# A sixth seven-product unit in the gate/up halves of an fp32 SwiGLU kernel, with earlier freed slots and another VectorE order

**Profile.** One profiled execution on the slowest core, in us unless ns is written; L12 is line 12 of the kernel. 1 busy time (PEld: TensorE's weight loads), 2 busy tenths in 40 slices (PEclk: granted clock), 3 DMA queues, 4 the chain that ended last, 5 costly groups with the idle time before them and its releaser, 6 DMA issues.

```text
span 1727.3 us, 21170 instructions
## 1 busy us (share of the span) xinstructions
PE 1714.9 (99%) x7708; PEld 1416.2 (82%) x7708; DVE 1470.9 (85%) x1319; ACT 1012.5 (59%) x969; POOL 242.4 (14%) x188
## 2 busy tenths in 40 slices
PE   9999999999999999999999999999999999999998
PEld 7888888888888888888888888888888888888886
DVE  6999999999989888755686558999999999989787
ACT  6665666556656545756654447555666565655454
POOL 4222222222000000000000006222222222000000
PEclk9999999999999999999999999999999999999999
DMA  7788888887767667675565557788878787577665
GB/s 235 233 242 231 234 245 231 239 231 230 232 198 235 208 213 249 184 231 172 170 195 171 198 179 250 225 239 234 234 229 251 227 244 224 200 220 230 207 201 207
DMA packets 150951, 380.26 MB, mean 220 GB/s; under 512 B 12748, under 2 KB 14932, under 8 KB 150100
## 3 DMA queue, kind: packets, MB, share of 16 engines
q1 hardware_dynamic: 134996, 350.33, 61.6%
q0 software_dynamic: 15840, 28.84, 10.7%
q10 hardware_dynamic: 32, 0.01, 0.0%
HBM read 374.94 MB, written 4.19 MB: 219 GB/s over the span
## 4 chain that ended last, share of the span: by engine, by line
PE 93%; DVE 3%; DMA 2%; issue 1%; ACT 1%; POOL 0%; DVEq 0%; SPq 0%; ACTq 0%; POOLq 0%
PE ps L1818 22%; PE ps L1820 22%; PE ps L1819 22%; PE ps L1705 8%; PE ps L1707 8%; PE ps L1706 8%; DMA u_raw<-in_ffn_w_up 1%; PE ps L1813 1%; DVE u_lo L1270 1%; DMA d_raw<-in_ffn_w_down 1%; PE ps L2028 1%; DVE w_lo L1132 0%; PE ps L1747 0%; PE ps L2040 0%; DVE tsum L1285 0%
## 5 line engine op out<-in xcount | busy, mean ns | idle before, releaser
L856 ACT CAST u_hi<-u_raw 128x2048 fp32r<-128x2048 f32 x160 | 306.0, 1913 | 186.4 <-DMA u_raw<-in_ffn_w_up 94.1
L1270 DVE TENSOR_TENSOR u_lo<-u_raw,u_hi 128x2048 fp32r<-128x2048 f32 x142 | 325.2, 2290 | 11.5 <-ACT u_hi L856 1.2
L1132 DVE TENSOR_TENSOR w_lo<-raw,w_hi 128x1024 fp32r<-128x1024 f32 x158 | 198.6, 1264 | 130.6 <-ACT w_hi L744 128.4
L744 ACT CAST w_hi<-raw 128x1024 fp32r<-128x1024 f32 x160 | 166.9, 1051 | 134.6 <-PE ps L1707 111.9
L1021 ACT CAST d_hi<-d_raw 128x2048 fp32r<-128x2048 f32 x80 | 153.0, 1913 | 127.8 <-DMA d_raw<-in_ffn_w_down 66.7
L1818 PE MATMUL ps<-u_hi,xT_hi 128*128 128x512 f32 x576 | 224.4, 390 | 0.0
L1820 PE MATMUL ps<-u_hi,xT_lo 128*128 128x512 f32 x576 | 224.3, 389 | 0.0
L1819 PE MATMUL ps<-u_lo,xT_hi 128*128 128x512 f32 x576 | 224.1, 389 | 0.0
L863 ACT CAST t_hi<-tsum 128x1536 fp32r<-128x1536 f32 x96 | 142.6, 1485 | 96.0 <-DVE tsum L1285 94.6
L1487 DVE TENSOR_TENSOR d_lo<-d_raw,d_hi 128x2048 fp32r<-128x2048 f32 x80 | 182.9, 2288 | 14.4 <-ACT d_hi L1021 11.0
L1818 PE MATMUL ps<-d_hi,hT_all 128*128 128x512 f32 x460 | 179.3, 390 | 1.0 <-DVE d_lo L1487 1.0
(11 more groups left out here) (212 smaller groups left out, 3196.4 us busy)
## 6 DMA issues: line engine op xcount, KB each, us to landing
d_raw<-in_ffn_w_down SPq DMA_DIRECT2D x50, 1024.0 KB, 5.4
raw<-in_w_in SPq DMA_DIRECT2D x80, 512.0 KB, 3.7
u_raw<-in_ffn_w_gate SPq DMA_DIRECT2D x34, 1024.0 KB, 5.3
u_raw<-in_ffn_w_up SPq DMA_DIRECT2D x30, 1024.0 KB, 5.1
u_raw<-in_ffn_w_up SPq DMA_DIRECT2D x100, 256.0 KB, 4.3
u_raw<-in_ffn_w_up SPq DMA_DIRECT2D x50, 512.0 KB, 3.7
u_raw<-in_ffn_w_gate SPq DMA_DIRECT2D x92, 256.0 KB, 4.0
u_raw<-in_ffn_w_gate SPq DMA_DIRECT2D x46, 512.0 KB, 3.7
```

The lines of the kernel that those rows point to most:

```text
L744: sc.copy(w_hi[:, s], raw[:, s]).then_inc(hi_ready, 1)
L856: sc.copy(unit(u_hi, p), unit(u_raw, p)).then_inc(unit_hi, 1)
L1132: ve.tensor_tensor(w_lo[:, s], raw[:, s], w_hi[:, s].bitcast(f32), ALU.subtract).then_inc(lo_ready, 1)
L1270: ve.tensor_tensor(unit(u_lo, p), unit(u_raw, p), unit(u_hi, p).bitcast(f32), ALU.subtract).then_inc(unit_lo, 1)
```

**Timings so far.**

| what | value |
| --- | --- |
| median time of the kernel before | 1731.5 us |
| span of the profiled execution | 1727.3 us |
| TensorE matmul busy | 1714.9 us (99%), 7708 matmuls |
| VectorE busy | 1470.9 us (85%) |
| ScalarE busy | 1012.5 us (59%) |
| GpSimd busy | 242.4 us (14%) |
| granted TensorE clock | 9 tenths or more in all 40 slices |
| share of TensorE in the chain that ended last | 93% |

**Task.**

```python
def swiglu(x, w_gate, w_up, w_down):
    return (jax.nn.silu(x @ w_gate) * (x @ w_up)) @ w_down

# x: (1, 256, 2048) float32, D_FF = 5632, one layer
h = x + 0.5 * rmsnorm(swiglu(rmsnorm(x, g1), wg1, wu1, wd1), p1)      # first FFN
z = rmsnorm(h, g2) @ w_in                                             # mixer: RG-LRU and short conv
h = h + rmsnorm(concat(y_lru, y_sc) @ w_out, p2)
h = h + 0.5 * rmsnorm(swiglu(rmsnorm(h, g3), wg2, wu2, wd2), p3)      # second FFN
```

**Patch.** The list `SEVEN` gets unit 5 in halves 1 to 8 of 0 to 9, so those have six seven-product units and two plain ones; half 0 has three and half 9 five, as before. The activation sums of unit 5 are made in half 0 on VectorE and kept in places of their own (`xs`). TensorE counts the slot as used after product M3, its last reader, on `unit_used`, and the buffer of sums as used after M7, on a new semaphore `t_used`. VectorE's order in a half is new: the low part of a seven-product unit is made in two instructions of 128x1024 (`seven_lo`), the first sum of the next unit (`first_sum`) comes ahead of the low part of the present unit's sums (`sums_lo`), and the last of the bank sums comes after the first sum of unit 2.

```diff
-    SEVEN = [(2, 4, 6)] + [(0, 2, 3, 4, 6)] * (HALVES - 1)
+    SEVEN = [(2, 4, 6)] + [(0, 2, 3, 4, 5, 6), (0, 2, 3, 4, 5, 6)] * TURN + [(0, 2, 3, 4, 6)]
...
+        xs = [over(f"xs{n}", [P, 2, P], f32r, (gpost_at + 4 * 3 * W, gpost_at + 4 * 3 * W + 8 * P, xs_at)[n]) for n in range(3)]
...
+        t_used = sem("t_used")
...
+        def t_freed(f, q, p):
+            return seven_count(f, q, p) - 2
...
+        def emptied_first(q, p):
+            return q[1] > 0 and p == SEVEN[q[1]][0]
...
-                        if old[1] >= 0 and seven(old, r):
-                            sync.wait_ge(pair_used, seven_count(f, old, r))
+                        if old[1] >= 0 and seven(old, r) and not emptied_first(old, r):
+                            sync.wait_ge(pair_used, pair_used_count(f, old, r))
...
             def sums_hi(f, q, p):
                 u = seven_sem(q, p)
                 if seven_place(q, p) > 1:
-                    act.wait_ge(unit_used, two_back(f, q, p))
+                    act.wait_ge(t_used, t_freed(f, q, p))
...
                 half_hi(f, q, 5)
+                if seven(q, 5):
+                    sums_hi(f, q, 5)
...
-            def half_sums(f, q, p):
-
-                n = seven_sem(q, p)
+            def seven_lo(f, q, p):
+
+                raw_u, hi, lo = unit(u_raw, p), unit(u_hi, p), unit(u_lo, p)
+                dve.wait_ge(unit_hi, unit_count(f, q, p))
+                dve.wait_ge(sums_done, sums_count(f, q, p, 1))
+                ve.tensor_tensor(lo[:, B22:B12 + 1:2], raw_u[:, B22:B12 + 1:2], hi[:, B22:B12 + 1:2].bitcast(f32),
+                                 ALU.subtract)
+                dve.wait_ge(sums_done, sums_count(f, q, p))
+                ve.tensor_tensor(lo[:, B21:B11 + 1:2], raw_u[:, B21:B11 + 1:2], hi[:, B21:B11 + 1:2].bitcast(f32),
+                                 ALU.subtract).then_inc(unit_lo, 1)
+
+            def first_sum(f, q, p):
+
                 dve.wait_ge(unit_raw[p % 4], raw_count(f, q, p))
                 dve.wait_ge(unit_sum[p], pair_count(f, q, p))
                 if seven_place(q, p) > 1:
-                    dve.wait_ge(unit_used, two_back(f, q, p))
+                    dve.wait_ge(t_used, t_freed(f, q, p))
...
                 ve.tensor_tensor(u[:, U2], b[:, B12], b[:, B22], ALU.subtract).then_inc(sums_done, 1)
+
+            def other_sums(f, q, p):
...
                 if seven(q, 3):
-                    half_sums(f, q, 3)
-                half_lo(f, q, 3)
-                if seven(q, 3):
+                    first_sum(f, q, 3)
+                    sums_lo(f, q, 2)
+                    other_sums(f, q, 3)
+                    if c % 2 == 0:
+                        pair_hidden(f, prev, 1)
+                    seven_lo(f, q, 3)
+                    first_sum(f, q, 4)
                     sums_lo(f, q, 3)
...
+                other_sums(f, q, 4)
+                seven_lo(f, q, 4)
+                if seven(q, 5):
+                    first_sum(f, q, 5)
+                    sums_lo(f, q, 4)
+                    other_sums(f, q, 5)
+                    seven_lo(f, q, 5)
+                    first_sum(f, q, 6)
+                    sums_lo(f, q, 5)
...
-                three(bank(M3), form("S4"), *raw_of(B22), emptied, False)
+                last = three(bank(M3), form("S4"), *raw_of(B22), emptied, False)
+                if not first:
+                    last.then_inc(unit_used, 1)
...
                 last = three(bank(M7), form("D1"), *sum_of(V3), first, end)
-                last.then_inc(unit_used, 1)
+                last.then_inc(t_used, 1)
```

More of the change, by code:

```diff
@@ L118, in hybrid_block_kernel @@
         FORMS.append(slice(FORM[3, name], n_forms))
+    for name in ("S1", "S2", "S4"):
+        FORM[5, name] = len(FORMS)
+        FORMS.append(FORM[5, name])
     NF = len(FORMS)
@@ L192, in hybrid_block_kernel @@
         sb("region", [P, (region_at - first + region_size) // 4])
+        xs_at = (nc.sbuf_base + 31) // 32 * 32
+        sb("xs_space", [P, 2, P])
         def at(name, shape, offset, dt=f32):
@@ L224, in hybrid_block_kernel, with made_form @@
         xT_at, gpost_at = ring_at + 3 * ring, resid_at + 4 * TOK * D
+        xs = [over(f"xs{n}", [P, 2, P], f32r, (gpost_at + 4 * 3 * W, gpost_at + 4 * 3 * W + 8 * P, xs_at)[n]) for n in range(3)]
+        xs32 = [over(f"xs32_{n}", [P, 2, P], f32, (gpost_at + 4 * 3 * W, gpost_at + 4 * 3 * W + 8 * P, xs_at)[n]) for n in range(3)]
+        def made_form(n):
+            if n < FORM[5, "S1"]:
+                return xf32[:, FORMS[n], 1], xf[:, FORMS[n], 0], xf[:, FORMS[n], 1]
+            m = n - FORM[5, "S1"]
+            return xs32[m][:, 1], xs[m][:, 0], xs[m][:, 1]
         xg = over("xg", [P, NF_D, 4, 2, P], f32r, xT_at)
@@ L346, in hybrid_block_kernel @@
         unit_raw = [sem(f"unit_raw{n}") for n in range(4)]
-        pair_raw = {p: sem(f"pair_raw{p}") for p in SEVEN[1]}
-        unit_sum = {p: sem(f"unit_sum{p}") for p in SEVEN[1]}
+        pair_raw = {p: sem(f"pair_raw{p}") for p in sorted(set(SEVEN[1] + SEVEN[2]))}
+        unit_sum = {p: sem(f"unit_sum{p}") for p in sorted(set(SEVEN[1] + SEVEN[2]))}
         pair_used = sem("pair_used")
@@ L448, in raw_count, with pair_used_count @@
                          sum(halves) * f + sum(halves[:q[1]]) + sum(raw_loads(q[1], p)))
[L450 to L453, removed]
+        def t_freed(f, q, p):
+            return seven_count(f, q, p) - 2
+        def emptied_first(q, p):
+            return q[1] > 0 and p == SEVEN[q[1]][0]
+        def pair_used_count(f, q, p):
+            counted = [[r for r in SEVEN[c] if not (c and r == SEVEN[c][0])] for c in range(HALVES)]
+            n = [len(x) for x in counted]
+            return turns(q, sum(n[1:1 + TURN]), sum(n) * f + sum(n[:q[1]]) + counted[q[1]].index(p) + 1)
         BLOCKS = [(0, 0), (0, 1), (1, 0), (1, 1), (0, 2), (0, 3), (1, 2), (1, 3)]
@@ L826, in form_hi_of @@
                     act.wait_ge(form_sum, NF * f + n + 1)
-                    sc.copy(xf[:, FORMS[n], 0], xf32[:, FORMS[n], 1]).then_inc(form_hi, 1)
+                    form, hi, lo = made_form(n)
+                    sc.copy(hi, form).then_inc(form_hi, 1)
             FORMS_AT = {GP + 5: (0, 1), GP + 6: (2,), GP + 7: (3,)}
@@ L898, in half_steps @@
                 half_hi(f, q, 5)
+                if seven(q, 5):
+                    sums_hi(f, q, 5)
                 if q[1] == 0:
-                    form_hi_of(f, 7, 8, 9)
+                    form_hi_of(f, 7, 8, 9, 10, 11, 12)
                 half_copy(f, q, 0)
@@ L908, in half_steps @@
                 if last:
-                    act.wait_ge(unit_used, unit_count(f, q, 2))
+                    act.wait_ge(t_used, seven_count(f, q, 2))
                     hidden_hi(f, 0)
@@ L1232, in fourth_sum, with sums_of_unit @@
                                  xf32[:, FORM[0, "S2"]:FORM_END:6, 1], ALU.subtract).then_inc(form_sum, 1)
[L1234 to L1244, removed]
+            def sums_of_unit(f, p):
+                base = NF * f + (7 if p == 3 else 10)
+                first = FORM[p, "S1"] if p == 5 else 7
+                s1, s2, s4 = (made_form(first + n)[0] for n in range(3))
+                dve.wait_ge(form_sum, base)
+                ve.tensor_tensor(s1, x32[:, 2 * p + 1, part(1)], x32[:, 2 * p, part(1)], ALU.add).then_inc(form_sum, 1)
+                dve.wait_ge(form_sum, base + 1)
+                ve.tensor_tensor(s2, s1, x32[:, 2 * p + 1, part(0)], ALU.subtract).then_inc(form_sum, 1)
+                dve.wait_ge(form_sum, base + 2)
+                ve.tensor_tensor(s4, x32[:, 2 * p, part(0)], s2, ALU.subtract).then_inc(form_sum, 1)
             def form_lo_of(f, *ns):
@@ L1248, in form_lo_of @@
                     dve.wait_ge(form_hi, NF * f + n + 1)
-                    if n in (4, 5, 7, 8):
+                    if n in (4, 5, 7, 8, 10, 11):
                         dve.wait_ge(form_sum, NF * f + n + 2)
-                    ve.tensor_tensor(xf[:, FORMS[n], 1], xf32[:, FORMS[n], 1], xf[:, FORMS[n], 0].bitcast(f32),
-                                     ALU.subtract).then_inc(form_lo, 1)
+                    form, hi, lo = made_form(n)
+                    ve.tensor_tensor(lo, form, hi.bitcast(f32), ALU.subtract).then_inc(form_lo, 1)
             FORMS_AT = {GP + 5: (0, 1), GP + 6: (2,), GP + 7: (3,)}
@@ L1278, in half_sums @@
                 if seven_place(q, p) > 1:
-                    dve.wait_ge(unit_used, two_back(f, q, p))
+                    dve.wait_ge(t_used, t_freed(f, q, p))
                 elif seven_place(q, p) == 1:
                     dve.wait_ge(form_sum, NF * (f + 1))
-                b, u = unit(u_raw, p), tsum[:, n]
+                b, u = unit(u_raw, p), tsum[:, seven_sem(q, p)]
                 ve.tensor_tensor(u[:, U2], b[:, B12], b[:, B22], ALU.subtract).then_inc(sums_done, 1)
+            def other_sums(f, q, p):
+                b, u = unit(u_raw, p), tsum[:, seven_sem(q, p)]
                 dve.wait_ge(sums_done, sums_count(f, q, p, 1))
```

(51 more changed lines are left out.)

**Estimate beforehand.** VectorE was to set the pace at 43.3 us a half against TensorE's 40.4: 2.2 us longer per changed half, 35 us over sixteen, less 6 absorbed, gives 29 on 1731.5, so 1760 us, range 1738 to 1780.

**Effect.** Run time went up by 4.6%.

The changed kernel takes 1811.7 us against 1731.0 us, a ratio of 1.0462 with a 95% interval of 1.0439 to 1.0486: 80 us slower. One of its four executions took 7273.1 us at a granted clock of 1.00; its cause is not known, and it is left out of the ratio. The span of its profiled execution is 1810.1 us, and it issues 48 matmuls less (7660 against 7708).

The account below looks back on a forecast made before the run.

Parts of the forecast that it names:

- The matmul saving: TensorE, changed halves: three matmuls less per changed unit save 0.69 us, 11 us over 8 halves in each of two FFNs.
- VectorE's work: VectorE, changed halves: two more sums and one more low part add 3.5 us, bringing work to 42.5 to 43 us.
- short waits: VectorE, changed halves: brief waits on top of its work bring a half to 43.3 us, above TensorE's 40.4 us.
- The interleaving: VectorE's new order: independent instructions follow each other, giving back some 0.2 us per seven-product unit, about 1 us a half.
- Earlier freed slots: Load queue: slots freed earlier help loads, which do not bound here; no size was given.
- VectorE's lead: Start of the changed halves: a lead of at most two buffers of sums absorbs some 3 us per FFN, 6 in all.
- The way to the other side: VectorE: new order removes contention and latency, work stays within 40.4 us, kernel takes 1720 us; chance 0.09 for over 0.2% faster.

**Why the prediction was right in direction and too small.**

The forecast was 1760 us, with a range of 1738 to 1780 us; the changed kernel took 1811.7 us. The main cause of the loss is that VectorE's work and waits together outgrew TensorE's time, as forecast: a half of the gate and up products took 44.8 us instead of 41.1, and the sixth unit's work alone accounts for 42 of the 80 us. Before the change TensorE was busy all the time in these halves, and VectorE had work for 38.4 to 40.7 us of each 41.1 us. The sixth seven-product unit takes 0.69 us of matmuls off a half and puts 3.5 us on VectorE. With that unit alone added to the kernel before, the kernel took 1774 us, 42 us more. With 3.6 us of idle subtractions added on VectorE in the same halves, and nothing else, it took 1772 us. The change lost 80 us, where 29 were forecast, and the runs with one part more each put the ratio to the kernel before at:

| kernel | ratio | us over the kernel before |
| --- | --- | --- |
| sixth unit alone | 1.0244 | 42 |
| and slots freed earlier | 1.0271 | 47 |
| and VectorE's new order | 1.0373 | 65 |
| and the wait at the loop's turn one product too late (the change) | 1.0462 | 80 |

The rows are steps of this one sequence and not prices of the parts, since the parts fill the same VectorE. Added alone to the kernel before, the earlier slots cost 16 us and the new order 40; both together, still without the sixth unit, cost 56 us, and in that sequence the unit adds only 9 us more with the right count.

Point by point:

- *The matmul saving, 11 us, comes to nothing where TensorE waits.* Right: 48 matmuls went, none of the changed halves became shorter, and the unit that saves them cost as much as idle work on VectorE that saves none.
- *VectorE's work, 42.5 to 43 us a half.* Right: 44.2 us where the product of gate and up is also made ("even" halves), 41.9 us in the others ("odd"), 43.1 on average.
- *With short waits 43.3 us a half.* Mis-sized. With the sixth unit and VectorE's old order halves took 45.0 and 43.1 us, 44.1 on average, so the waits are 1.1 us where 0.3 to 0.8 was forecast. With the new order both kinds took 44.8 us.
- *The interleaving gives back about 1 us a half.* This is the step that failed outright. The gaps themselves closed as priced: where VectorE never waits, the distance from one first sum to the next fell from 5.92 us (210.27 to 216.19, sixth unit in the old order) to 5.67 us (217.69 to 223.36, the changed kernel). But in even halves only 0.2 us of it arrived (45.0 to 44.8), and odd ones became 1.7 us longer (43.1 to 44.8). I priced what it does to gaps between instructions and did not follow what it puts at the head of the queue. A first sum waits for a load, or for the buffer of sums that TensorE frees two units back. In the old order VectorE made the low part of the unit before's sums first, 1.7 us of ready work; in the new one that work stands behind the wait and then in front of the low part that TensorE needs. With the new order alone the kernel took 1772.5 us against 1729.7, and VectorE idled 4.6 us of a 43.2 us half. The Trainium skill says in "PSUM — Partial Sum Buffer", section "Engine vs sequencer instructions", that the queues of ScalarE, VectorE and GpSimd are strict first in, first out. The trace agrees: the low part of unit 3's sums followed its neighbour's first sum at 209.25 us, after a wait of 1.17 us that it had no part in. Two other parts of the new order cost as well. In that kernel TensorE waited 15.8 us in all for low parts of units, 6.8 us for the last bank sum, which was moved behind a first sum, and 4.2 us behind a collision with GpSimd in the first FFN. No run separates the three, so how the 40 us, or the 18 us beside the sixth unit, divide among them stays open.
- *Earlier freed slots help loads, which do not bound.* Wrong: alone they made the kernel 16 us slower, beside the sixth unit 5 us. Loads of a unit not yet needed went out together with the accumulating load of the unit before, which then landed after 5.9 to 7.8 us instead of 4.4 to 5.9. That the one delays the other is read from the traces, not isolated.
- *VectorE's lead absorbs 6 us.* About right with the old order: the halves' 2.95 us over 41.1, sixteen times, are 47 us, of which 42 arrived at the end.
- *Not seen at all: the count at the turn of the loop, 15 us.* A wait counted products in a list that the change made uneven, and was one product, that is one unit, too high at the second turn in each FFN. The half there took 49.0 and 49.9 us instead of 44.8, and the next one 46.4 and 46.6. With the right number alone the changed kernel took 1796.7 us. It was to be found in the diff, by working out the wait's number for both turns.

The way to the other side, that contention and latency make up much of VectorE's busy time, did not come about: with its old order and the sixth unit VectorE was busy for all but 0.9 and 1.3 us of a half.

**What to carry to other kernels.**

Before work is moved from a full engine to another, add the price to the second engine's busy time in that very stage; TensorE at 100% there says nothing of what is free beside it, and here 3.5 us put on an engine with 1.6 us to spare outweighed 0.7 us saved. In an in-order queue an instruction that may wait belongs behind all work that is ready, above all behind work that another engine will need (here low parts and a bank sum); gaps of 0.25 us saved in each unit did not pay for waits of 1.2 to 1.7 us. And where a loop's waits are reckoned from lists of unequal length, work out each count for the first and the second turn: here a number too high broke nothing and showed only as one long half.

**What the hardware showed beside that.**

GpSimd kept VectorE out. In the first FFN of the changed kernel, two VectorE instructions on 128x8 numbers ran into GpSimd's low part of unit 1 and took 2.3 us each; in the kernel before they came at 97.18 and 97.39 us, just ahead of GpSimd's start at 97.62, and took 0.17 us each. VectorE's timeline after the change:

```profile
98.17 0.17 DVE L1625 TENSOR_SCALAR soft<-soft 128x8 f32<-128x8 f32 x1
98.37 2.29 DVE L1626 SCALAR_TENSOR_TENSOR sp<-soft 128x8 f32<-128x8 f32 x1
100.70 2.30 DVE L1628 TENSOR_SCALAR sp8n<-sp 128x8 f32<-128x8 f32 x1
```

GpSimd's timeline in the same place:

```profile
98.25 2.38 POOL L727 TENSOR_TENSOR u_lo<-u_raw,u_hi 128x1024 fp32r<-128x1024 f32 x1 [0.21 <-ACT u_hi L880]
100.61 2.36 POOL L728 TENSOR_TENSOR u_lo<-u_raw,u_hi 128x1024 fp32r<-128x1024 f32 x1
```

The two took 4.3 us more than before. The bank sums behind them started at 103.03 us instead of 97.59, and TensorE waited 3.3 us for one. With the new order alone, the first sum of unit 2, 0.68 us where GpSimd is idle and 1.24 us in the old place (at 224.68 in the kernel before), took 1.84 us (at 194.15) beside GpSimd's work, while the bank sums that read PSUM kept their 0.68 us. The Trainium skill, "SBUF — State Buffer", section "SBUF: two separate sides", describes a port pair that the two engines share under an exclusive lock, which VectorE needs for two SBUF inputs or in a 2-port mode; the unhurt bank sums, with one input in PSUM, agree. The second of the small instructions, a TENSOR_SCALAR, has only one input; whether it ran in a 2-port mode the trace does not show. With the last bank sum moved behind that first sum, TensorE waited 0.6 to 0.7 us for its bank in 10 of 18 halves with the new order alone, and 0.5 to 0.7 us in 15 of 18 in the changed kernel.

The late load also cost clock. After 3.18 us without work TensorE's granted clock was 0.62 over the next 7 us, between its levels of 1.2 and 2.4 GHz, and matmuls started 0.43 us apart instead of 0.23:

```profile
283.00:290.00 7.00, 7.00 (x21) 5.46 (x21) 6.97 (x8) 5.57 (x4) 2.22 (x1) 0.62 0.15 26
290.00:297.00 7.00, 7.00 (x33) 5.79 (x32) 7.00 (x8) 1.49 (x1) 3.42 (x3) 1.00 0.65 212
```

Twelve matmuls at that distance are 2.4 us more than at 0.23 us. The waits of about 1 us in the other halves left the clock at 1.00.
